# Delta-rule convolutions token by token through HBM instead of on turned activations

**Profiler page.** How to read it: one execution, slowest core, us unless ns; L and a number is a source line. 1 busy time by engine, 2 the same in 40 slices (tenths; PEclk the granted TensorE clock), 3 DMA queues, 4 the chain that set the end, 5 groups by cost and what they waited for, 6 DMA issues and landing times.

```text
span 2356.4 us, 28332 instructions
## 1 busy us (share of the span) xinstructions
PE 2344.4 (99%) x11368; PEld 1928.0 (82%) x11368; DVE 1431.4 (61%) x1708; ACT 1179.5 (50%) x1688; POOL 259.5 (11%) x344
## 2 busy tenths in 40 slices
PE   9999999999999999999999999999999999999998
PEld 7888888888888888888888777788888888888887
DVE  6656665675666555665865556476455555457775
ACT  6544454454445444555645455465444444445664
POOL 0063005306300530000000010000000000000000
PEclk9999999999999999999999999999999999999999
DMA  7565457546545754666674454466655655555554
GB/s 223 188 187 169 145 179 191 167 145 185 169 145 179 190 169 162 230 205 202 209 240 161 158 166 145 142 206 221 192 185 188 191 193 181 195 195 190 190 193 142
DMA packets 241425, 430.80 MB, mean 183 GB/s; under 512 B 32276, under 2 KB 36637, under 8 KB 241294
## 3 DMA queue, kind: packets, MB, share of 16 engines
q1 hardware_dynamic: 228240, 413.45, 54.9%
q10 hardware_dynamic: 13054, 15.54, 2.1%
HBM read 423.66 MB, written 5.29 MB: 182 GB/s over the span
## 4 chain that ended last, share of the span: by engine, by line
PE 99%; ACT 0%; issue 0%; DVE 0%; ACTq 0%; POOLq 0%; POOL 0%; DVEq 0%
PE gemm L1352 30%; PE gemm L1354 30%; PE gemm L1353 30%; PE side L944 3%; PE side L1042 1%; PE side L1275 1%; PE side L1290 0%; PE side L1314 0%; PE side L1101 0%; PE side L1046 0%; PE side L1244 0%; PE side L1158 0%; PE side L1149 0%; PE side L1087 0%; PE side L1067 0%
## 5 line engine op out<-in xcount | busy, mean ns | idle before, releaser
L1779 DVE TENSOR_TENSOR weight_lo<-weight_raw,weight_hi 128x1024 fp32r<-128x1024 f32 x776 | 964.5, 1247 | 732.7 <-ACT weight_hi L1380 730.7
L1380 ACT ACTIVATE weight_hi<-weight_raw 128x1024 fp32r<-128x1024 f32 x780 | 821.1, 1056 | 849.1 <-PE gemm L1354 818.9
L1352 PE MATMUL gemm<-weight_hi,x_hi 128*128 128x512 f32 x2368 | 937.8, 396 | 0.3 <-DVE weight_lo L1779 0.3
L1354 PE MATMUL gemm<-weight_hi,x_lo 128*128 128x512 f32 x2368 | 922.8, 390 | 0.0
L1353 PE MATMUL gemm<-weight_lo,x_hi 128*128 128x512 f32 x2368 | 922.0, 389 | 0.0
L1352 PEld LDWEIGHTS gemm<-weight_hi,x_hi 128*128 128x128 f32 x2368 | 444.7, 188 | 97.6 <-issue 8.6
L1354 PEld LDWEIGHTS gemm<-weight_hi,x_lo 128*128 128x128 f32 x2368 | 444.4, 188 | 94.1
L1353 PEld LDWEIGHTS gemm<-weight_lo,x_hi 128*128 128x128 f32 x2368 | 445.0, 188 | 88.8 <-issue 0.5
L1352 PE MATMUL gemm<-weight_hi,lhs_hi 128*128 128x512 f32 x736 | 287.1, 390 | 0.0
L1354 PE MATMUL gemm<-weight_hi,lhs_lo 128*128 128x512 f32 x736 | 286.4, 389 | 0.0
L1353 PE MATMUL gemm<-weight_lo,lhs_hi 128*128 128x512 f32 x736 | 286.3, 389 | 0.0
(11 more groups left out here) (200 smaller groups left out, 1018.9 us busy)
## 6 DMA issues: line engine op xcount, KB each, us to landing
weight_raw<-in_w_in_dram SPq DMA_DIRECT2D x206, 1024.0 KB, 5.1
weight_raw<-in_w_out_dram SPq DMA_DIRECT2D x48, 1024.0 KB, 5.1
weight_raw<-in_w_gate_dram SPq DMA_DIRECT2D x44, 1024.0 KB, 5.1
weight_raw<-in_w_up_dram SPq DMA_DIRECT2D x44, 1024.0 KB, 5.2
weight_raw<-in_w_down_dram SPq DMA_DIRECT2D x44, 1024.0 KB, 5.0
arena<-rel_line ACTq DMA_DIRECT2D x8, 384.0 KB, 6.2
weight_raw<-in_w_in_dram SPq DMA_DIRECT2D x4, 512.0 KB, 6.8
arena<-delta_blocks ACTq DMA_DIRECT2D x16, 128.0 KB, 5.2
```

The costliest lines, as they stand in the source:

```text
L1352: e.matmul(pair[i][:, :], xh[:, s], wh, start=first, stop=False)
L1354: m = e.matmul(pair[i][:, :], xl[:, s], wh, start=False, stop=last)
L1380: return e.activation(o, i, ACT.Copy, scale=scale)
L1779: return e.tensor_tensor(o, x, y, op)
```

**Old kernel.**

| what | value |
|---|---|
| median time | 2359.39 us |
| profiled execution's own time | 2358.32 us |
| its span in the profile | 2356.4 us |
| TensorE matmul (PE) busy | 2344.4 us, 99% |
| TensorE weight load (PEld) busy | 1928.0 us, 82% |
| VectorE (DVE) busy | 1431.4 us, 61% |
| ScalarE (ACT) busy | 1179.5 us, 50% |
| GpSimd (POOL) busy | 259.5 us, 11% |
| chain that ended last | PE 99% |
| moved by DMA | 430.80 MB, mean 183 GB/s |
| granted TensorE clock | 0.999 |

**Computes.**

```python
def _causal_conv_silu(x, w):
    kw = w.shape[0]                      # 4
    s = x.shape[1]                       # 256 tokens
    xp = jnp.pad(x, ((0, 0), (kw - 1, 0), (0, 0)))
    y = sum(w[j].astype(jnp.float32) * xp[:, j:j + s] for j in range(kw))
    return jax.nn.silu(y)
...
    qkv = _causal_conv_silu(dn_qkv, dn_conv_w)         # 3 x 2048 channels
    dq, dk_, dv_ = jnp.split(qkv, 3, axis=-1)
    dq = _l2norm(_heads(dq, DN_HEADS))                 # 16 heads of 128
    dk_ = _l2norm(_heads(dk_, DN_HEADS))
    dv_ = _heads(dv_, DN_HEADS)
    ...
    h_b = _gated_delta_chunkwise(dq, dk_, dv_, beta, g)
```

**Modification.** The convolution is done on tokens x channels. The evicted block is written to HBM behind three rows of zeros (`rowsout`), and read back three times, one, two and three rows earlier (`shift`). The four taps are read from HBM as rows of 512 channels, broadcast to all partitions (`taprows`), into two blocks that lie where later activations will stand. VectorE multiplies the unshifted block by its tap, GpSimd the three shifted ones, and VectorE adds them up (`tap`). After SiLU, ScalarE sums the squares of q and k from SBUF without a turn; q and k are turned once (`yturn`) for the products of the delta rule; v is not turned, and beta is applied to it in place. The taps as columns are no longer loaded and turned at the start.

```diff
-    def kept_conv(key, slot):
+    def token_conv(key, slot):
         put(slot, "kept", key)
-        for c in (0, 2):
-            put(slot + 1, "convturn", key, c)
-            put(slot + 2 + c, "convtap", key, c)
-        put(slot + 5, "convsilu", key)
+        put(slot + 1, "rowsout", key)
+        put(slot + 2, "taprows", key)
+        put(slot + 3, "shift", key)
+        put(slot + 6, "tap", key, 0)
+        for z in range(1, CONV):
+            put(slot + 6 + z, "tap", key, z)
+        put(slot + 10, "convsilu", key)
...
         for key in (f"dk{g}", f"dq{g}"):
-            s0 = END[key] + (9 if key == "dk0" else 7 if key == f"dk{g}" else 8)
-            put(s0, "dnorm", key, 0), put(s0, "dnorm", key, 1)
+            put(END[key] + 11, "dnorm", key, 0), put(END[key] + 11, "dnorm", key, 1)
+            put(END[key] + 12, "yturn", key, 0), put(END[key] + 12, "yturn", key, 2)
...
-        put(s + 36, "dv", g, 0), put(s + 36, "dv", g, 1)
+        put(s + 36, "dv", g)
...
 # TensorE
-        def convturn(key, c):
-            ...
-            turn_pair(p, blk("raw", key), c).then_inc(sem("pe:convturn"))
-        def dnorm(key, i):
+        def yturn(key, c):
             w.wait_ge(*at("dve:convsilu", key))
-            p, y = open_bank("dnorm", key, i), blk("y", key)
-            for h in range(HB):
-                m = turn(p[:, h * P:(h + 1) * P], y[:, h * T + i * P:h * T + (i + 1) * P])
-            m.then_inc(sem("pe:dnorm"))
+            p = open_bank("yturn", key, c)
+            turn_pair(p, blk("y", key), c).then_inc(sem("pe:yturn"))
-        def dv(g, i):
-            ...
-            for h in range(HB):
-                m = turn(p[:, h * P:(h + 1) * P], y[:, h * T + i * P:h * T + (i + 1) * P])
-            m.then_inc(sem("pe:dv"))
...
 # ScalarE
+        def taprows(key):
+            c = {"dk": DN_W, "dq": 0, "dv": 2 * DN_W}[kind_of(key)] + number_of(key) * NC
+            for z in range(2):
+                load(claim("taps", key, z).rearrange("p (j n) -> p j n", j=2),
+                     a["dn_conv_w"][0, 2 * z:2 * z + 2, c:c + NC].unsqueeze(0).broadcast_to([P, 2, NC]),
+                     f"dma:taprows{CONV_KEYS.index(key) % 2}")
+        def rowsout(key):
+            n = CONV_KEYS.index(key)
+            w.wait_ge(*at("act:kept", key))
+            w.wait_ge(*at("dve:kept", key))
+            load(s_dram[n, CONV - 1:CONV - 1 + T, :].rearrange("(t p) n -> p t n", p=P),
+                 by_tile(blk("raw", key)), f"dma:rowsout{n % 2}")
+        def shift(key):
+            n = CONV_KEYS.index(key)
+            w.wait_ge(*at("dma:rowsout", key))
+            w.wait_ge(sem("dma:zero_rows"), 16)
+            for j in range(1, CONV):
+                load(by_tile(claim("shifted", key, j)),
+                     s_dram[n, CONV - 1 - j:CONV - 1 - j + T, :].rearrange("(t p) n -> p t n", p=P), f"dma:shift{n % 2}")
         def dnorm(key, i):
-            g, p = number_of(key), bank("dnorm", key, i)
+            g, y, th = number_of(key), heads(blk("y", key), i), heads(blk("th", key), i)
             ...
-                s = e.activation(p[:, h * P:(h + 1) * P], p[:, h * P:(h + 1) * P], ACT.Square,
+                s = e.activation(th[:, h, :], y[:, h, :], ACT.Square,
                                  accum_out=stat(4 * HB, "squares", g)[:, z + h:z + h + 1])
+        def yturn(key, c):
+            yc = by_head(claim("yc", key))
+            w.wait_ge(*at("pe:yturn", key, c))
+            copy(yc[:, c:c + 2, :], by_head(bank("yturn", key, c), 2)).then_inc(sem("act:yturn"))
...
 # VectorE
-        def convtap(key, c):
-            ...
+        def tap(key, z):
+            y = claim("y", key) if z == 0 else blk("y", key)
+            if z == 0:
+                w.wait_ge(*at("dma:taprows", key))
+                w.wait_ge(*at("act:kept", key))
+                w.wait_ge(*at("dve:kept", key))
+                tt(by_tile(y), by_tile(blk("raw", key)), over(tap_row(key, 0), 1, NT), ALU.mult).then_inc(sem("dve:tap"))
+            else:
+                w.wait_ge(*at("dve:tap", key, z - 1))
+                w.wait_ge(*at("pool:tap", key, z))
+                tt(y, y, blk("shifted", key, z), ALU.add).then_inc(sem("dve:tap"))
-        def dv(g, i):
-            ...
+        def dv(g):
+            y, hb = units(blk("y", f"dv{g}")), stat(NT * HB, "hb", g)
+            w.wait_ge(*at("dve:convsilu", f"dv{g}"))
+            w.wait_ge(*at("dve:dss:ck", g))
+            tt(y, y, over(hb, 2, P), ALU.mult).then_inc(sem("dve:dv"))
...
 # GpSimd
+        def tap(key, z):
+            if z == 0:
+                return
+            S = by_tile(blk("shifted", key, z))
+            w.wait_ge(*at("dma:taprows", key))
+            w.wait_ge(*at("dma:shift", key))
+            tt(S, S, over(tap_row(key, z), 1, NT), ALU.mult).then_inc(sem("pool:tap"))
```

More of the change, by code:

```diff
@@ L60 @@
 NBLK = 15
+TAP_HOMES = (3, 7)
 BLK = 1024
@@ L184 @@
     END[JOBS[_j][0]] = _i + 1
+CONV_KEYS = [f"{kind}{g}" for g in range(4) for kind in ("dk", "dq", "dv")]
 EVICT = {
@@ L233, in side_table @@
     put(6, "cols")
-    def kept_conv(key, slot):
+    def token_conv(key, slot):
         put(slot, "kept", key)
-        for c in (0, 2):
-            put(slot + 1, "convturn", key, c)
-            put(slot + 2 + c, "convtap", key, c)
-        put(slot + 5, "convsilu", key)
+        put(slot + 1, "rowsout", key)
[5 more added lines that the diff above has]
+        put(slot + 10, "convsilu", key)
     for key in ("dk0",):
-        kept_conv(key, END[key])
+        token_conv(key, END[key])
     s = END["gates"]
@@ L379 @@
     "scalars": ("gate0", "gate1", "gate2", "fsum", "rel0", "rel1"),
-    "conv": ("convturn", "convtap", "convsilu"),
+    "conv": ("taprows", "rowsout", "shift", "tap", "convsilu", "yturn"),
     "delta": ("dnorm", "dss", "drhs", "ddecay", "dmask", "dsc", "dinv", "dT", "dX", "dY", "dv", "du0",
@@ L401 @@
 for _engine, _names in {
-        "pe": "cols0 cols xturn gate1 fsum rel1 convturn dnorm dsc dX dv du0 dbu du1 do dout chan mdec mscore "
+        "pe": "cols0 cols xturn gate1 fsum rel1 yturn dsc dX du0 dbu du1 do dout chan mdec mscore "
               "mturn mnum mout ggate2 gsum gscore gkend gstate go gout alog aturn apv fturn",
-        "act": "xturn sqsum kept tanh convtap convsilu dnorm du0 du1 donorm dout chan mexp mturn msq mout "
+        "act": "xturn sqsum kept tanh yturn convsilu dnorm du0 du1 donorm dout chan mexp mturn msq mout "
                "ggabs ggexp ggln gkend gsq gout aexp aturn apv fturn",
-        "dve": "cols xturn kept silu gate0 gate2 fsum rel0 rel1 convtap convsilu dsc dT dX dv dbu do "
+        "dve": "cols xturn kept silu gate0 gate2 fsum rel0 rel1 tap convsilu dsc dT dX dv dbu do "
                "dgate mdec mm mden mgate mgated yb yhalf ya yres x1w gload ggate0 ggate2 ggate3 gscore ggated anorm res2 res4 fact "
                "fturn fweight",
-        "pool": "nscale dss drhs dmask donorm dgate mrhs msq gsq anorm tail"}.items():
+        "pool": "nscale tap dss drhs dmask donorm dgate mrhs msq gsq anorm tail"}.items():
     for _name in _names.split():
@@ L414, in signals @@
 def signals(engine, name, args, part):
+    if name == "tap" and engine == "pool":
+        return args[1] > 0
     if name == "apv" and engine == "act":
@@ L449, in block_table @@
             n = number_of(key) if key not in ("gq", "gk") else 0
[L450 to L454, removed]
+            last = {"mv": ("pe:mnum", n), "gv": ("pe:go", n), "av": ("pe:apv", n, 3)}
+            if kind in ("dk", "dq", "dv"):
+                live(("raw", key), ("kept", key), ("dve:tap", key, 0), ("dma:rowsout", key))
+                for z in range(1, CONV):
+                    live(("shifted", key, z), ("shift", key), ("dve:tap", key, z))
+                for z in range(2):
+                    live(("taps", key, z), ("taprows", key), ("dve:tap", key, 3), home=NBLK + TAP_HOMES[z])
+            else:
+                live(("raw", key), ("kept", key), last.get(kind, ("pe:chan", key, 2)))
+        if kind == "dv":
+            live(("y", key), ("tap", key, 0), ("pe:du1", n))
             live(("th", key), ("convsilu", key), ("dve:convsilu", key))
+        if kind in ("dk", "dq"):
+            live(("y", key), ("tap", key, 0), ("pe:yturn", key, 2), ("act:dnorm", key, 1))
+            live(("th", key), ("convsilu", key), ("act:dnorm", key, 1))
+            live(("yc", key), ("yturn", key, 0), ("pe:dsc", n, 5))
         if kind in ("mq", "mk", "gq", "gk", "aq", "ak"):
@@ L524, in bank_table @@
     t = []
-    same = {"cols0": "dve", "cols": "dve", "fsum": "dve", "rel1": "dve", "dnorm": "act", "dsc": "dve",
-            "dX": "dve", "dv": "dve", "du0": "act", "dbu": "dve", "du1": "act", "do": "dve", "dout": "act",
+    same = {"cols0": "dve", "cols": "dve", "fsum": "dve", "rel1": "dve", "yturn": "act", "dsc": "dve",
+            "dX": "dve", "du0": "act", "dbu": "dve", "du1": "act", "do": "dve", "dout": "act",
```

(73 more changed lines are left out.)

8 lines of the change are left out of this document (removed).

**Effect.** The edit cost 4.4% of the run time.

The changed kernel takes 2463.49 us (median of four runs, 2460.51 to 2464.55) against 2359.43 us beside it: a ratio of 1.044, 95% interval 1.0423 to 1.0456. It is 104 us slower.

The account below looks back on a forecast made before the run. The prediction took TensorE to bound the kernel where the change acts: 2359.4 - 14.0 us of turns + 2 us for late rows = 2347.4 us, predicted as 2347 us, between 2343.5 and 2362, with a 0.74 chance of faster by over 0.2%.

Parts of the forecast that it names:

- 128 turns: On TensorE: 192 128x128 turns removed around the convolution, 64 added behind it; net 128 at 0.109 us, 14.0 us saved.
- the DMA engines to be nearly full: Inside a run of three keys: about 3 MB per key every eight slots, 24 us, beside weights keeping DMA busy 54.9%.
- the shifted rows to land late: Rows read back from HBM land late, GpSimd multiplies late, VectorE waits in order before its weight splits; 2 us allowed.
- the split weights run three slots: VectorE's split weights run about three slots, some 9 us, ahead of TensorE, which should cover most of the lateness.
- allowance: Time added over the whole kernel for late rows and products that the split weights' lead does not cover: 2 us.
- worst case: Late products outlast the lead; TensorE stands for two at half the keys or one at each: 25 us, ending at 2370 us.
- GpSimd's three products: GpSimd's multiplications of the shifted rows by their taps, three of 2.1 us each.
- VectorE's load: ScalarE and VectorE were said to hardly change their load and not to be on the chain.

**Why the prediction was wrong.**

**What was right.** The prediction took 128 turns off TensorE at 0.109 us each, 14.0 us. The trace after has them gone at that price. It also expected the DMA engines to be nearly full within a run of keys, the shifted rows to land late and VectorE to wait in its order in front of the weight splits. The changed kernel shows this: between 311 and 326 us the DMA engines are full, one key's shifted rows land 14.56 us after the issue that the chain follows, and VectorE waits 68.1 us in all for GpSimd's products. VectorE's operations on two 128x1024 blocks, from the instruction groups (count, busy us, mean ns, idle us before them):

```profile
L1806 DVE TENSOR_TENSOR arena<-arena 128x1024 f32<-128x1024 f32 x55 | 91.9, 1670 | 69.0 <-POOL arena L2354 68.1 <-DMA arena<-in_dn_conv_w_dram 0.7
```

The busy times by stretch of the changed kernel (us, busy of PE, PEld, DVE, ACT, POOL, then PEclk, DMA share, GB/s):

```profile
311.00:326.00 15.00, 15.00 (x68) 12.43 (x67) 6.57 (x6) 4.29 (x5) 0.16 (x1) 1.00 1.03 322
326.00:335.00 9.00, 5.02 (x23) 3.82 (x21) 6.64 (x3) 2.43 (x3) 7.88 (x3) 1.00 0.44 159
```

**The step that failed.** The prediction said that the split weights run three slots, some 9 us, ahead, that this covers most of the lateness, and allowed 2 us for the whole kernel. The allowance was too small by some sixty times: the loss is 118 us (104 us and the 14 us saved). Its own worst case, 25 us, was also nearly five times too small. In the changed kernel VectorE waited 68.1 us for products and was busy 50.6 us longer than without them (1479.1 against 1428.5 us). Over 12 keys that is 9.9 us each, more than the whole lead as the prediction put it.

**The main cause** of the 104 us is that, for one key after another, VectorE loses more than its lead in front of its weight splits: it waits for rows that come late, and then it is blocked while GpSimd multiplies them. With GpSimd's products left out in the change's own slots (three of the four taps were then not computed) the kernel took 2386.2 us (27 us over the kernel before). With the taps three slots later, their rows loaded three slots later too, and the products kept it took 2398.9 us (38 us over), and with both 2355.7 us (3.5 us under). Neither alone makes the 104 us; each is worth 30 to 77 us, according to whether the other is there. With the products kept and the trip through HBM left out, so that VectorE did not wait for them, it took 2405.7 us (45 us over). In the 27 us there is a second lateness: the weights, which share the DMA engines, also land later (ScalarE waited 96.1 us for them in the changed kernel, 21.9 us before), and this is not parted from the late rows.

**The blocking was not in the prediction at all.** It counted GpSimd's three products as time on GpSimd, 2.1 us each, and took VectorE's load as hardly changed. In the changed kernel VectorE's addition took 3.32 us and its split 3.36 us while products ran, and 1.2 us otherwise. With the products added to the kernel before, where nothing waits for them, two splits took 6.24 us. The Trainium skill, in SBUF — State Buffer, section "Who interferes with whom", says that a VectorE instruction with two inputs in SBUF contends with a GpSimd instruction that reads SBUF. The Trainium skill, in SBUF — State Buffer, section "Summary: rules for kernel authors", adds that the second of such a pair to issue blocks until the first is through. By that rule an estimate for a split beside a product is the product's 2.1 us and its own 1.2 us, 3.3 us; the trace agrees with 3.32 to 3.42 us. The Trainium skill, in SBUF — State Buffer, section "Who interferes with whom", says too that DMA does not contend with a compute engine; with the taps later, all the traffic and no products the splits took 1243 ns, against 1247 ns before, which agrees. The trace of the kernel before had this to be read, in a stretch where GpSimd happened to multiply one block. VectorE's timeline and GpSimd's there:

```profile
260.19 4.06 DVE L1779 TENSOR_TENSOR weight_lo<-weight_raw,weight_hi 128x1024 fp32r<-128x1024 f32 x2
```

```profile
260.35 2.81 POOL L2331 TENSOR_TENSOR arena<-arena,stats 128x1024 f32<-128x1024 f32 x1 [0.28 <-DVE stats L1779]
```

Two splits took 4.06 us there, not 2.4 us. In the kernel before the taps read one operand from PSUM. With three products per key added to that kernel six of its taps still took 2.42 us beside them, as without: the change made the convolution on VectorE into operations that can be blocked, and put on GpSimd what blocks them.

**The loss is handed on.** A late VectorE evicts the next key's block late, and ScalarE stands in front of the store of that block, in order, and rounds no weights meanwhile. ScalarE's timeline in the changed kernel:

```profile
336.84 0.37 ACTq L1398 DMA_DIRECT2D before_convolution<-arena  x1
337.31 1.06 ACT L1390 ACTIVATE weight_hi<-weight_raw 128x1024 fp32r<-128x1024 f32 x1 [8.88 <-DVE arena L1809]
```

In all ScalarE waited 64.9 us in this way before rounding weights, at seven places; the kernel before has no such wait. So a lead of three slots is not there anew for each key, as an allowance of 2 us for the whole kernel supposes.

**The clock was a second term that was missing.** In the profiled executions the span grew by 104.6 us: TensorE's idle time by 84.8 us, and its busy time by 19.8 us although 14.0 us of turns were gone, so the remaining matmuls took 33.8 us longer. TensorE's timeline, and busy times by stretch, of the changed kernel:

```profile
330.63 0.39 PE L1364 MATMUL gemm<-weight_hi,x_lo 128*128 128x512 f32 x1
335.01 0.50 PE L1362 MATMUL gemm<-weight_hi,x_hi 128*128 128x512 f32 x1 [3.99 <-DVE weight_lo L1806]
...
336.40 0.63 PE L1363 MATMUL gemm<-weight_lo,x_hi 128*128 128x512 f32 x1
336.83 0.63 PE L1364 MATMUL gemm<-weight_hi,x_lo 128*128 128x512 f32 x1
```

```profile
336.00:339.00 3.00, 3.00 (x9) 2.32 (x8) 3.00 (x5) 1.06 (x1) 0.00 (x0) 0.50 0.43 155
339.00:344.00 5.00, 5.00 (x27) 4.21 (x26) 3.52 (x4) 3.70 (x13) 0.00 (x0) 1.00 1.00 306
```

After 3.99 us without a matmul the granted clock is soon at 0.50, the lower of its two levels (1.2 GHz), and matmuls start every 0.43 us instead of every 0.23 us; in the stretch from 339 to 344 us it is back at 1.00. Added up over the trace's clock rows, TensorE was busy for 63 us at 0.50, which loses half of that, 32 us (an estimate), nearly all of the 33.8 us. So the waits cost about two fifths more than their own length here (33.8 beside 84.8 us).

**What stays open.** With the later taps and without products the kernel took 2355.7 us, 10 us above the 2345 us that the turns alone would give. TensorE still waited 7.8 us for split weights there, nearly all of it in four waits of 1.8 us, one for each group of four heads. The chain in front of one of them (start, us, what):

```profile
348.39 2.91 POOL stats L2354
351.33 1.08 DVE stats L1809 x2
...
354.32 1.14 DVE weight_lo L1806
```

VectorE stands there behind GpSimd's 2.91 us on the statistics of the norms and some 3 us of its own on them, and only then splits. The kernel before has this step too, and TensorE does not wait at it. At the same four places TensorE waited 4.5 to 5.1 us each with the products on VectorE (19.0 us in all), and 6.6 to 7.8 us each with the taps later and the products on GpSimd (30.0 us of the 41.6 us that it waited for split weights). What a run of keys takes from the lead is paid at this next stop of VectorE. Whether moving the statistics away from it gives the rest back was not tried. The later taps went with later tap rows, since the blocks of these are busy longer, so the two are not parted. The kernel with the later taps and the products on VectorE, 2379.7 us, computes the whole convolution and is still 20.5 us slower than the kernel before: a version of this change that computes everything and gains was not found.

**What to carry to other kernels.**

Count an operation on GpSimd as time on VectorE too wherever VectorE works on two operands from SBUF at that time, and look in the trace for an operation of VectorE that takes nearly three times as long as its kind. Compare the lead of a prefetched operand with the sum of all that falls into one period (waits for data, blocked time, extra operations), not with each alone, and see whether it is rebuilt before the next period. A small saving on the engine that bounds the kernel (here 14 us) is quickly lost when what feeds it works in order, and a wait of TensorE can cost more than its length by the clock (here 33.8 us beside 84.8 us).

**What the runs showed of the hardware.**

- Two-input operations of VectorE and GpSimd on blocks of 128x1024 floats in SBUF alternate: three products took 9.09 us, and three operations of VectorE beside them 3.42 us each, instead of 1.21 us. Operations of VectorE with one operand from PSUM kept their time beside such products (six taps in 2.42 us).
- The weight stream and the shifted rows together filled the DMA engines at 322 GB/s (share 1.03, packets of about 2 KB). Three loads of 512 KB beside the weights had landed 14.56 us after the issue that the chain follows, and a weight piece of 1 MB took 11.4 us in that stretch, 5.1 us in the median of the whole span.
- After 3.99 us of idling TensorE ran at a granted clock of 0.50 in the stretch from 336 to 339 us, with matmuls 0.43 us apart.
